# Loads for the last norm moved into the last expert steps of a decoder layer

**Profile.** The page is one execution under the profiler, slowest core; times in us unless marked ns, Lnnn a source line. Parts: engine busy times, 40 slices in busy tenths (PEclk is TensorE's granted clock), DMA queues, the critical chain, the costliest instruction groups (busy, mean ns, idle before and its releaser), DMA issues. The chain is left out here.

```text
span 2767.2 us, 42720 instructions
## 1 busy us (share of the span) xinstructions
PE 2301.0 (83%) x17664; PEld 1524.8 (55%) x17664; DVE 810.4 (29%) x1904; ACT 492.8 (18%) x1236; POOL 482.6 (17%) x710
## 2 busy tenths in 40 slices
PE   7699999999999975667668848998999948999940
PEld 2287888888888863445445535444444624444420
DVE  1222111121112202223323347775242330111108
ACT  1000000000000002333312336654000001111111
POOL 1000111011100123433220014553000011122100
PEclk9679999999999996888878979999999769999975
DMA  9946778768786655755389544535854447888653
GB/s 355 336 153 248 293 284 311 273 228 298 268 301 255 240 184 206 268 190 230 138 274 363 152 125 127 160 143 178 285 190 142 182 163 296 312 341 316 254 196 126
DMA packets 182405, 649.32 MB, mean 235 GB/s; under 512 B 32901, under 2 KB 51173, under 8 KB 154496
## 3 DMA queue, kind: packets, MB, share of 16 engines
q1 hardware_dynamic: 135160, 427.83, 43.7%
q0 software_dynamic: 44032, 208.76, 20.2%
q10 hardware_dynamic: 3024, 9.96, 1.0%
HBM read 705.94 MB, written 158.49 MB: 312 GB/s over the span
## 5 line engine op out<-in xcount | busy, mean ns | idle before, releaser
L3163 PE MATMUL bank<-weights,hsT 128*64 128x512 f32 x512 | 229.8, 603 | 11.7 <-DMA weights<-in_w_gate_up,gidx 10.9
L2406 PE MATMUL bank<-weights 128*128 128x512 f32 x512 | 232.0, 614 | 7.4 <-DMA weights<-in_w_o 7.4
L3164 PE MATMUL bank<-weights,hsT 128*64 x512 | 229.7, 602 | 0.0
L548 PE MATMUL bank<-weights 128*128 128x256 f32 x960 | 214.9, 382 | 0.5 <-ACT proj_stage L613 0.5
L548 PE MATMUL bank<-even_pages,weights 128*128 128x256 f32 x960 | 215.2, 382 | 0.0
L548 PE MATMUL bank<-even_pages 128*128 128x256 f32 x960 | 211.6, 381 | 1.7 <-issue 1.7
L548 PEld LDWEIGHTS bank<-even_pages,weights 128*128 128x128 f32 x960 | 179.9, 190 | 48.4 <-issue 12.6
L548 PEld LDWEIGHTS bank<-weights 128*128 128x128 f32 x960 | 181.9, 191 | 37.4 <-issue 13.1
L548 PEld LDWEIGHTS bank<-even_pages 128*128 128x128 f32 x960 | 181.1, 190 | 38.8 <-issue 14.8
L2406 PEld LDWEIGHTS bank<-weights 128*128 128x128 f32 x512 | 100.2, 198 | 132.1 <-issue 132.0
L3163 PEld LDWEIGHTS bank<-weights,hsT 128*64 128x64 f32 x512 | 69.8, 139 | 127.9 <-issue 124.3
(11 more groups left out here) (521 smaller groups left out, 3341.3 us busy)
## 6 DMA issues: line engine op xcount, KB each, us to landing
weights<-in_w_gate_up SPq DMA_DIRECT2D x32, 2048.0 KB, 9.6
weights<-in_w_in SPq DMA_DIRECT2D x60, 1024.0 KB, 14.0
out<-in_cache_dil POOLq DMA_DIRECT2D x28, 2044.0 KB, 11.8
weights<-in_w_ada SPq DMA_DIRECT2D x43, 1024.0 KB, 9.0
weights<-in_w_ada SPq DMA_DIRECT2D x16, 2048.0 KB, 19.7
weights<-in_w_o SPq DMA_DIRECT2D x16, 2048.0 KB, 9.9
wd<-in_w_down SPq DMA_DIRECT2D x16, 2048.0 KB, 8.5
proj_stage<-in_w_ada SPq DMA_DIRECT2D x21, 1024.0 KB, 6.3
```

The costliest lines, as they stand in the source:

```text
L548: last = pe.matmul(bank[q][i][:, 0:HB], a[:, k, q, :], b[:, k, :], start=(start and k == 0), stop=(k == 7), skip_group_check=True)
L2406: mm = pe.matmul(u_bank[u % 5][:, :], R.xt[:, k, t * P:(t + 1) * P], R.ring[:, sl + k // 8, k % 8, :], start=(k == 0), stop=(k == KT - 1))
L3163: pe.matmul(gu_bank[HALF:P, :], hsT[j % 2][:, k, HALF:P], R.ring[:, 2 * (j % 2) + half, k % 8, :], start=(k == 0), stop=(k == KT - 1))
L3164: last = pe.matmul(gu_bank[0:HALF, :], hsT[j % 2][:, k, 0:HALF], either(R.weights, slot, GU, k * BLK), start=(k == 0), stop=(k == KT - 1))
```

**Starting point.**

| | before |
|---|---|
| median of 3 runs | 2772.07 us |
| profiled execution, its own time | 2769.07 us |
| profiled execution, span | 2767.2 us |
| TensorE busy | 2301.0 us (83%) |
| VectorE busy | 810.4 us (29%) |
| ScalarE busy | 492.8 us (18%) |
| GpSimd busy | 482.6 us (17%) |
| DMA, mean over the span | 235 GB/s |

**Reference program.**

```python
def layer_norm(x, g, b):
    mu = jnp.mean(x, -1, keepdims=True)
    var = jnp.mean(jnp.square(x - mu), -1, keepdims=True)
    return (x - mu) * lax.rsqrt(var + 1e-5) * g + b

# in trunk_layer, after the attention and the first norm
h = x * (1 + sc2) + sh2
f = hier_moe(h, w_rg, b_rg, w_re, b_re, w_gu, w_dn)   # two of 16 experts per row
x = layer_norm(ALPHA * x + (1 + g2) * f, ln_g[1], ln_b[1])
```

**Modification.** The loads of the last norm are split in three. The seventeen small ones (the averaging matrix, and the sample rows' residual, factor and norm vectors) are issued after the down weights of step 8. The norm's gain and the four residual tiles are issued when the gate and up matmuls of step 14 are done, into the half of the ring that step 14 used and into a buffer of gathered rows. The factor `g` and the offset `lnb` follow when the down matmuls of step 14 are done, into the down weights of that step. The results go to the other half of the ring and to `R.xt`. The buffers of gathered rows are now allocated outside the expert phase, and the small vectors have a buffer of their own.

```diff
 def last_views(R, W):
-    v = {"x0": gwd[:, 0, :], "x1": gwd[:, 1, :], "lng": W["n2_lng"][:, :], "lnb": spare[:, D:2 * D], "xs": spare[:, 2 * D:2 * D + BLK]}
...
+    first = W["wd"][:, 0].rearrange("p t c -> p (t c)")
+    v = {f"x{t}": ring[:, t * D:(t + 1) * D] for t in range(4)}
+    v.update({"lng": W["hs"][:, 0], "g": first[:, 0:D], "lnb": first[:, D:2 * D]})
+    for i, n in enumerate(("xs", "fg", "flng", "flnb")):
+        v[n] = W["n2_small"][:, i * BLK:(i + 1) * BLK]
+    v["avg"] = R.dilT[:, :, :].rearrange("p h t -> p (h t)")
 def pair_views(R):
-    return [[ring[:, (2 * t + i) * D:(2 * t + i + 1) * D] for i in range(2)] for t in range(4)]
+    place = [ring[:, (4 + n) * D:(5 + n) * D] for n in range(4)] + [beside[:, n * D:(n + 1) * D] for n in range(4)]
+    return [[place[2 * t + i] for i in range(2)] for t in range(4)]
-def load_last(R, W, eng, down_done):
+def load_last_small(R, W, eng):
...
-    eng.wait_ge(down_done, 4 * NE)
...
+    eng.dma_start(v["avg"], R.i["avg"]).then_inc(R.last_in, 16)
     for j in range(4):
         q = slice(32 * j, 32 * j + 32)
         eng.dma_start(four("xs")[q], folded(R.x1d[SEQ:TOK, :], j)).then_inc(R.last_in, 16)
...
+def load_last(R, W, eng):
+    v = last_views(R, W)
+    eng.dma_start(v["lng"], R.i["ln_g"][0, 1:2, :].to_broadcast([P, D])).then_inc(R.last_in, 16)
+    for t in range(4):
+        eng.dma_start(v[f"x{t}"], R.x1d[t * P:(t + 1) * P, :]).then_inc(R.last_in, 16)
+def load_last_vectors(R, W, eng):
+    v = last_views(R, W)
+    eng.dma_start(v["g"], R.modd[0:1, 3 * D:4 * D].to_broadcast([P, D])).then_inc(R.last_in, 16)
+    eng.dma_start(v["lnb"], R.i["ln_b"][0, 1:2, :].to_broadcast([P, D])).then_inc(R.last_in, 16)
 def phase_experts(R, W, w_gu, w_dn, first):
-        hs = [R.sb(f"hs{i}", [P, D], ctx=ctx) for i in range(2)]
+        hs = [W["hs"][:, i] for i in range(2)]
...
                 eng.dma_start(W["wd"][:, j % 2], w_dn[j].rearrange("(p t) c -> p t c", p=P)).then_inc(s[f"wd_in{j % 2}"], 16)
+                if j == 8:
+                    load_last_small(R, W, eng)
+            eng.wait_ge(R.ring_used, gu_done(NE - 2))
+            eng.wait_ge(s["hsT_ps"], 4 * (NE - 2) + 4)
+            load_last(R, W, eng)
+            eng.wait_ge(s["dn"], 4 * (NE - 2) + 4)
+            load_last_vectors(R, W, eng)
             eng.wait_ge(R.ring_used, gu_done(NE - 1))
-            load_last(R, W, eng, s["dn"])
             eng.wait_ge(s["y_out0"], 16 * (NE // 2))
             eng.wait_ge(s["y_out1"], 16 * (NE // 2))
 def build(nc, ins, outs):
-            W["n2_lng"] = R.sb("n2_lng", [P, D], ctx=c)
+            W["hs"] = R.sb("hs", [P, 2, D], ctx=c)
+            W["n2_small"] = R.sb("n2_small", [P, 4 * BLK], ctx=c)
```

More of the change, by code:

```diff
@@ L2644, in last_views @@
 def last_views(R, W):
-    flat = R.xt[:, :, :].rearrange("p k t -> p (k t)")
-    spare = W["wd"][:, 0:2].rearrange("p a t c -> p (a t c)")
-    gwd = W["wd"][:, 2]
-    v = {"x0": gwd[:, 0, :], "x1": gwd[:, 1, :], "lng": W["n2_lng"][:, :], "lnb": spare[:, D:2 * D], "xs": spare[:, 2 * D:2 * D + BLK]}
-    v.update({n: flat[:, i * D:(i + 1) * D] for i, n in enumerate(("g", "x2", "x3"))})
-    for i, n in enumerate(("fg", "flng", "flnb", "avg")):
-        v[n] = spare[:, i * BLK:(i + 1) * BLK]
+    ring = R.ring.rearrange("p a b c -> p (a b c)")
+    first = W["wd"][:, 0].rearrange("p t c -> p (t c)")
[4 more added lines that the diff above has]
+    v["avg"] = R.dilT[:, :, :].rearrange("p h t -> p (h t)")
     return v
 def pair_views(R):
-    ring = R.ring[:, :, :, :].rearrange("p a b c -> p (a b c)")
-    return [[ring[:, (2 * t + i) * D:(2 * t + i + 1) * D] for i in range(2)] for t in range(4)]
-def load_last(R, W, eng, down_done):
+    ring = R.ring.rearrange("p a b c -> p (a b c)")
+    beside = R.xt.rearrange("p k t -> p (k t)")
+    place = [ring[:, (4 + n) * D:(5 + n) * D] for n in range(4)] + [beside[:, n * D:(n + 1) * D] for n in range(4)]
+    return [[place[2 * t + i] for i in range(2)] for t in range(4)]
+def load_last_small(R, W, eng):
     v = last_views(R, W)
@@ L2699, in phase_last_norm @@
         fold = {n: R.sb("n2f_" + n, [P, NB, P], ctx=ctx) for n in ("f0", "f1")}
-        avg = v["avg"][:, 0:P]
+        avg = v["avg"]
         gws = R.sb("n2_gws", [P, 2], ctx=ctx)
@@ L3100, in gather @@
                     eng.wait_ge(s["hsT_ps"], 4 * (j - 2) + 4)
-                eng.indirect_dma_start(out=hs[j % 2][:, :], out_offset=None, in_=R.hd,
+                eng.indirect_dma_start(out=hs[j % 2], out_offset=None, in_=R.hd,
                                        in_offset=bass.IndirectOffsetOnAxis(ap=own[:, 0, j:j + 1], axis=0),
@@ L3125, in _ @@
             for i in range(2):
-                eng.memset(hs[i][:, :], 0.0).then_inc(s["hs_zero"], 1)
+                eng.memset(hs[i], 0.0).then_inc(s["hs_zero"], 1)
             eng.wait_ge(s["hs_zero"], 2)
```

**Outcome.** The kernel now needs 0.69% less time.

The changed kernel took 2752.96 us, the median of seven runs (2746.05 to 2764.82), against 2772.07 us before in runs beside it (2769.09 to 2778.92). The ratio is 0.9931, with a 95% interval of 0.9907 to 0.9956. A second series of the same two kernels gave 2758.72 us (2748.82 to 2762.38) against 2769.13 us, ratio 0.9958, interval 0.9936 to 0.9979. Both are faster, and their medians differ by 19.1 and by 10.4 us.

The account below looks back on a forecast made before the run. The prediction took the gap between the last expert step and the norm, filled by 24 load issues and their 8 MB, as the bound. Weighing 16.9 us earlier gave 2772.1 - 16.9 = 2755.2 us, range 2749 to 2761 us.

Parts of the forecast that it names:

- The loads are taken off the path and nothing is given back behind it: Last expert step to last norm: 24 issues and 8 MB leave the gap; later pairs land faster than VectorE's 7 us each.
- What remains is a scatter of about 8.6 us and a first pair of results of 8 us: After the last expert step: scatter from 2661.4 lands about 2669, first pair takes 8 us, weighing starts at 2677.
- backlog of some 2 MB: Before the change, the first pair of expert results took 9.36 us behind some 2 MB of other traffic.
- The forecast gain of 16.9 us: Gap before the norm: ScalarE's first weighing moves from 2693.91 to 2677, 16.9 us earlier.
- the term of 8 us: After the scatter: eight result loads go out at once and the first pair lands in 8 us instead of 9.36.
- The issues of the loads hold the queue: SyncE queue after the last matmul: 24 load issues come before the expert results; small-load issues hold it some 19 us.
- TensorE does not wait for anything on account of the small loads in step 8, since 1.1 MB is about 3 us of traffic: Steps after step 8's down weights: gate and up weights load about two 24 us steps ahead, so no TensorE wait expected.
- strongest way to a slower result: Step 9 or 10: small loads delay foreign weights, TensorE loses 24 us, about 2779 us; chance of any slower result 0.03.
- The sum, 2755.2 us: Whole kernel: 2772.1 - 16.9 = 2755.2 us, with nothing given back later.

**Why the prediction was right in its time and wrong in one of its steps.**

The main cause of the gain is that 8 MB of loads no longer stand between the last expert step and the norm. Before the change ScalarE sat idle for 33.4 us there, with the DMA engines busy at share 1.02; after it, 11.8 us, in each of the two profiled executions. That is 21.5 us. With the large loads put back behind the last step the idle time was 26.5 us, with the small ones put back it was 16.3 us: the large loads are worth 14.6 us of it, the small ones 4.5, and the other 2.4 us show only where both stand there together.

- *The loads are taken off the path and nothing is given back behind it: right.* From the first weighing to the end it is 73.3 us both before and after.
- *What remains is a scatter of about 8.6 us and a first pair of results of 8 us: right in the main, one term was mis-sized.* The 8.6 us were a median over transfers made under traffic, most of them loads of the results and not scatters; 2661.4 and 8.6 make 2670.0, where the forecast took about 2669. In the empty stretch the scatter landed 3.3 us after its issue (9.6 us before), and the weighing began 7.7 us after the results' loads went out. The "backlog of some 2 MB" before the first pair was smaller: all large loads had landed by then, and the packet records show some 0.4 MB of small ones still to move. The forecast gain of 16.9 us became 21.5 us in the gap. One wait on this path is not in the forecast: GpSimd drains for 6.6 us once the scatter has landed, and only then does the norm's phase open. It opened at 2688.7, a few tenths of a microsecond after the first pair had landed, so the term of 8 us held, but what released the weighing was the end of that drain and not the results.
- *The issues of the loads hold the queue: half right.* They did, but mostly as a result. Sixteen small issues took 19.9 us behind the large loads (the seventeenth, of the averaging matrix, went out just ahead of them, at 2663.48), all seventeen 9.3 us without them, and seven large loads whose issues took 3.6 us still cost 14.6 us. What filled most of the gap was traffic. Of the 4.5 us that the small loads cost alone, the queue itself makes 3.9: with them put back alone the scatter had landed at 2663.1, and the results' loads went out behind the last small issue, at 2667.07.
- *TensorE does not wait for anything on account of the small loads in step 8, since 1.1 MB is about 3 us of traffic: wrong.* This is the step that failed. The traffic was reckoned by bytes at the rate of large loads. The seventeen loads of 64 KB went at 156 to 261 GB/s, read in stretches of 0.6 us, where large ones run at 400 to 435. The DMA engines were already 0.87 busy in these steps; they filled up, and SyncE issued the first half of step 9's own weights 7.5 us late, right ahead of the second half; and foreign weights, which have one step of lead and not two, landed up to 24.6 us after their issue instead of 11.7 at most. Step 9 took 35.4 us instead of 24.1, in both profiled executions (35.6 in the second). Without small loads in that place, steps 3 to 14 (counted from 0) took 24.1 us each. The forecast had this as its strongest way to a slower result, foreign weights of step 9 or 10 pushed back, but priced at a whole step of 24 us and thought unlikely; it came at 11.3 us, and the gain in the gap outweighed it.
- *The sum, 2755.2 us: right, but in part by luck, as two errors cancel in part.* By the traces the change is worth 21.5 - 11.3 = 10.2 us where 16.9 were forecast; from the first gated product of the experts to the end, the two profiles of the change are 10.1 and 10.3 us shorter than that of before. The second series, 10.4 us between the medians, agrees. The first, 19.1 us, is more than the traces account for. Several of its runs are as fast as runs without the long step, down to 2746 us; none of those was profiled, so it stays open whether step 9 was shorter in them or their earlier phases were. The start of the expert phase alone, which the change does not touch, varied by 15 us between profiles.

How the loss in step 9 divides is settled only in part. Holding back the gate and up weights of step 9 until both halves could go out together, without the small loads' traffic, made the step 2.5 us longer, of 11.3. But it made the foreign load land 18.4 us after its issue where 10.9 were usual and 24.6 came with the small loads, and the first 5.5 us of such a delay cost nothing. So the bunching alone does not make the 11.3 us, but it makes more than half of the delay behind them; what the traffic would cost without the bunching stays open. With ScalarE issuing the small loads, the traffic could not be priced by itself, because one issue held ScalarE for 14.0 us; a foreign load took 18.9 us to land there.

With the seventeen small loads at the start of the last step instead, where DMA is nearly idle, the kernel took 2747.98 us against 2770.87 before: the 21.5 us of the gap are then kept, 22.9 us between the medians. From the first gated product to the end that kernel is 21.8 us shorter than the one before.

**What to carry to other kernels.**

Before loads are moved ahead of a bottleneck, look at the DMA share of the steps they move into and not only at their bytes: 1.1 MB in small pieces cost 11.3 us in a step that was 0.87 busy and nothing in one that was nearly idle. Look for the load with the shortest lead there, not the one issued by the same queue. And take a transfer's landing time from rows with the traffic that will be left, since the same scatter landed in 9.6 us under load and in 3.3 without.

**What the runs showed of the hardware.**

The small loads went at about half the rate. They are 128 pieces of 512 bytes each (64 KB), and the GB/s line of the DMA view, for the stretch 2449.4 to 2473.5 of the changed kernel in 40 slices, shows it from the 20th slice on:

```profile
GB/s 0 0 381 136 272 408 408 435 435 435 136 381 60 296 412 427 400 411 377 196 175 209 261 217 167 156 169 222 167 205 190 321 200 317 338 435 408 408 354 408
```

The Trainium skill, page "DMA: Bandwidth & Descriptors", section "Specifications", gives 512 bytes as the least transfer for line rate. Here the rate was halved while pieces of just that size ran, but the size alone does not explain it. In the packet records of this execution the first 384 pieces, among them the averaging matrix, which goes to all 128 partitions, took 27 ns each in the median, and the last 1792 took 45 to 68 ns in the medians of 128 each; with the small loads put behind the last matmul, on DMA engines that were not full, all took 27 ns. An estimate from 512 bytes in 27 ns is 303 GB/s over 16 engines. Sixteen of the seventeen loads also write only 32 of the 128 partitions each, and eight are broadcasts of one row; no run here separates these from the size.

In the wait of 8.3 us TensorE had no work, and its granted clock fell: it was 0.72 in the mean over the 8.4 us of that wait, 0.62 in the next 7.4 us, then 1.00 again. The two levels are 1.2 and 2.4 GHz, so these means are of stretches spent partly at the lower one. Windows of after (granted clock third from the end):

```profile
2497.70:2506.10 8.40, 0.10 (x2) 0.04 (x1) 0.00 (x0) 0.60 (x1) 3.02 (x3) 0.72 0.94 327
2506.10:2513.50 7.40, 7.40 (x22) 3.48 (x24) 0.00 (x0) 0.00 (x0) 0.00 (x0) 0.62 0.53 223
2513.50:2522.00 8.50, 8.50 (x44) 3.59 (x42) 1.29 (x2) 0.00 (x0) 0.99 (x1) 1.00 0.59 224
```

So a wait of 8.3 us cost 11.3. The Trainium skill, page "TensorE: Matmul & The Clock Gate", Part 1, says that an idle array falls to half clock and that activity brings it back; these rows agree.

A wait that the loads had hidden shows in the changed kernel. At the end of the expert phase GpSimd drains after the scatter has landed; the row of that line (duration in ns, least, median and greatest, then the first and the last start):

```profile
L3071 POOLq DRAIN  x2: 34/3310/6587, 2681.4 to 2688.4; - x2
```

The first of the two took 6.6 us, from 2681.4 to 2688.0, as it did in all eight profiles, and the norm's phase opened at 2688.7. Before, the same drain began at 2671.2 and was over long before the results came. This is why the idle time is put down to `n_eps` and why it is 11.83 or 11.84 us in five runs. It costs little yet: the second of the first pair's two loads went out at 2681.55 and landed 7.0 us later, at 2688.5, a few tenths of a microsecond before the weighing at 2688.86. A kernel without this drain was not tried. By these times a faster first pair would gain almost nothing here unless the drain went too.
